# A ring of eight places for expert weights, and twelve zero products ahead of the down products of further blocks

## The edit

The ring places and the spare places become one ring of eight double places: chunk number c of the whole sequence (six per expert) goes to place c mod 8 and waits for the chunk eight before it. As 24 chunks fill the ring three times, the loops of all engines take four experts per pass instead of two, and what was indexed by `u` now is by `u % 2` where it has two copies. Both mixtures are changed so. In the further blocks of the second experts, twelve zero products stand between the wait for the transposed activations and the down products.

```diff
 CHUNK = 2
 CHUNKS = 12 // CHUNK
 SPARES = 4 // CHUNK
+PLACES = CHUNKS + SPARES
+UNROLL = 4
 SCRATCH = 2048
 TWO_PI = 2 * np.pi
 SIN2PI = 6.283185
...
 
         full = [sem(f"ring_full{s}") for s in range(RING)]
         freed = sem("ring_freed")
-        part_full = {n: [sem(f"moe{n}_chunk_full{d}") for d in range(CHUNKS)] for n in (1, 2)}
-        spare_full = {n: [sem(f"moe{n}_spare_chunk_full{d}") for d in range(SPARES)] for n in (1, 2)}
+        place_full = {n: [sem(f"moe{n}_place_full{p}") for p in range(PLACES)] for n in (1, 2)}
 
         def slot_ap(i, shape):
             v = ring[:, i % RING, 0:int(np.prod(shape))]
             return v.rearrange("p (a b) -> p a b", b=shape[1])
 
-        def chunk_ap(at, d):
-
-            s = (at + d * CHUNK) % RING
+        def place_ap(at, p):
+
+            if p >= CHUNKS:
+                return spare[p - CHUNKS]
+            s = (at + p * CHUNK) % RING
             return ring[:, s:s + CHUNK, :].rearrange("p a b -> p (a b)")
 
         def weights(eng, key):
...
         def run_experts(eng, n, further, first, begin=lambda *_: None):
 
 
-            with eng.Fori(0, E // GROUP[n] // 2) as it:
-                for u in range(2):
-                    g = it * 2 + u
+            with eng.Fori(0, E // GROUP[n] // UNROLL) as it:
+                for u in range(UNROLL):
+                    g = it * UNROLL + u
                     more = eng.value_load(tabI[0:1, 0, bass.ds(g, 1)], min_val=0, max_val=MAXB[n] - 1)
                     before = eng.value_load(tabI[0:1, 1, bass.ds(g, 1)], min_val=0, max_val=E * (MAXB[n] - 1))
                     begin(it, u, g)
...
                 name, part = ("gate", "up", "down")[d * CHUNK // 4], d % (4 // CHUNK)
                 return A["moe_w_" + name][bass.ds(group * (4 // CHUNK) + part, 1)].rearrange("e p c -> p (e c)")
 
-            def moe1_chunk(group, d):
-                sp.dma_start(chunk_ap(moe1_at, d), moe1_source(group, d)).then_inc(part_full[1][d], 16)
-
-            def moe1_spare(group, d):
-                sp.dma_start(spare[d], moe1_source(group, d)).then_inc(spare_full[1][d], 16)
+            def moe1_chunk(group, u, d):
+                p = (u * CHUNKS + d) % PLACES
+                sp.dma_start(place_ap(moe1_at, p), moe1_source(group, d)).then_inc(place_full[1][p], 16)
 
             s1, s2 = S[1, "first"], S[2, "first"]
 
-            def free1(d, groups):
+            def used1(d, groups):
                 sp.wait_ge((gates_used, s1["hidden"], s1["down"])[d * CHUNK // 4], groups)
+
+            def moe1_next(it, u, d):
+                before = u * CHUNKS + d - PLACES
+                used1(before % CHUNKS, it * UNROLL + before // CHUNKS + 1)
+                moe1_chunk(it * UNROLL + u, u, d)
 
             for d in range(CHUNKS):
                 sp.wait_ge(freed, moe1_at + (d + 1) * CHUNK - RING)
-                moe1_chunk(0, d)
+                moe1_chunk(0, 0, d)
             sp.wait_ge(filled, nth(filled, ("mod columns", 5)))
-            for d in range(SPARES):
-                moe1_spare(1, d)
-            for d in range(SPARES, CHUNKS):
-                free1(d, 1)
-                moe1_chunk(1, d)
-            with sp.Fori(1, E // 8) as it:
+            for u in range(1, UNROLL):
                 for d in range(CHUNKS):
-                    free1(d, it * 2 - 1 if d < SPARES else it * 2)
-                    moe1_chunk(it * 2, d)
-                for d in range(SPARES):
-                    sp.wait_ge(gates_used, it * 2)
-                    moe1_spare(it * 2 + 1, d)
-                for d in range(SPARES, CHUNKS):
-                    free1(d, it * 2 + 1)
-                    moe1_chunk(it * 2 + 1, d)
+                    if u == 1 and d < SPARES:
+                        moe1_chunk(u, u, d)
+                    else:
+                        moe1_next(0, u, d)
+            with sp.Fori(1, E // GROUP[1] // UNROLL) as it:
+                for u in range(UNROLL):
+                    for d in range(CHUNKS):
+                        moe1_next(it, u, d)
             for i in range(n1, len(chunks)):
                 key, src, shape = chunks[i]
                 at = index[key]
                 if at - RING < front2_at:
-                    d = (at - RING - moe1_at) % RING // CHUNK
-                    free1(d, E // 4 - 1 if d < SPARES else E // 4)
+                    last = E // GROUP[1] * CHUNKS - PLACES + (at - moe1_at) % RING // CHUNK
+                    used1(last % CHUNKS, last // CHUNKS + 1)
                 else:
                     sp.wait_ge(freed, n1 + at - RING - front2_at + 1)
                 sp.dma_start(slot_ap(at, shape), src).then_inc(full[at % RING], 16)
...
                 w = A["w_gu_2"][bass.ds(e, 1), d] if d < ups else A["w_dn_2"][bass.ds(e, 1), d - ups]
                 return w.rearrange("e p c -> p (e c)")
 
-            def moe2_chunk(e, d):
-                sp.dma_start(chunk_ap(moe2_at, d), moe2_source(e, d)).then_inc(part_full[2][d], 16)
-
-            def moe2_spare(e, d):
-                sp.dma_start(spare[d], moe2_source(e, d)).then_inc(spare_full[2][d], 16)
-
-            def free2(d, experts):
+            def moe2_chunk(e, u, d):
+                p = (u * CHUNKS + d) % PLACES
+                sp.dma_start(place_ap(moe2_at, p), moe2_source(e, d)).then_inc(place_full[2][p], 16)
+
+            def used_by2(d, experts):
 
                 ups = 8 // CHUNK
                 if d == ups - 1:
...
                 else:
                     sp.wait_ge(used2, experts * (CHUNKS - 2) - (CHUNKS - 2) + (d + 1 if d < ups else d))
 
+            def moe2_next(it, u, d):
+                before = u * CHUNKS + d - PLACES
+                used_by2(before % CHUNKS, it * UNROLL + before // CHUNKS + 1)
+                moe2_chunk(it * UNROLL + u, u, d)
+
             for d in range(CHUNKS):
                 sp.wait_ge(freed, min(n1 + moe2_at + (d + 1) * CHUNK - RING - front2_at, len(chunks)))
-                moe2_chunk(0, d)
+                moe2_chunk(0, 0, d)
             sp.wait_ge(emptied, nth(emptied, ("O", 2, 15)))
-            for d in range(SPARES):
-                moe2_spare(1, d)
-            for d in range(SPARES, CHUNKS):
-                free2(d, 1)
-                moe2_chunk(1, d)
-            with sp.Fori(1, E // 2) as it:
+            for u in range(1, UNROLL):
                 for d in range(CHUNKS):
-                    free2(d, it * 2 - 1 if d < SPARES else it * 2)
-                    moe2_chunk(it * 2, d)
-                for d in range(SPARES):
-                    free2(d, it * 2)
-                    moe2_spare(it * 2 + 1, d)
-                for d in range(SPARES, CHUNKS):
-                    free2(d, it * 2 + 1)
-                    moe2_chunk(it * 2 + 1, d)
+                    if u == 1 and d < SPARES:
+                        moe2_chunk(u, u, d)
+                    else:
+                        moe2_next(0, u, d)
+            with sp.Fori(1, E // UNROLL) as it:
+                for u in range(UNROLL):
+                    for d in range(CHUNKS):
+                        moe2_next(it, u, d)
             for tt in range(TT):
                 for h in range(2):
                     sp.wait_ge(madeV, nth(madeV, ("out", tt, h)))
...
 
             def group_tile(it, u, j, shape):
 
-                d, part = j // CHUNK, j % CHUNK
-                if u == 1 and d < SPARES:
-                    pe.wait_ge(spare_full[1][d], it * 16 + 16)
-                    w = spare[d]
-                else:
-                    pe.wait_ge(part_full[1][d], it * 16 + 16 if d < SPARES else it * 32 + 16 * u + 16)
-                    w = chunk_ap(moe1_at, d)
+                part, at = j % CHUNK, u * CHUNKS + j // CHUNK
+                p = at % PLACES
+                pe.wait_ge(place_full[1][p], it * (16 * UNROLL * CHUNKS // PLACES) + 16 * (at // PLACES) + 16)
+                w = place_ap(moe1_at, p)
                 return w[:, part * SLOT:(part + 1) * SLOT].rearrange("p (a b) -> p a b", b=shape[1])
 
             def hidden_group(it, u, s, xs, first):
...
                     pe.wait_ge(x["spread_onehot"], q + 1)
                     spread_turn(x, ohsM, 1, 0)
                     pe.wait_ge(x["actT"], q + 1)
+                    occupy(7, int(12), True)
                     down_strips(it, u, x)
                     pe.wait_ge(x["ys"], q + 1)
                     pe.wait_ge(x["spread"], q + 1)
...
 
                 def first(it, u, e):
 
-                    hidden2(it, u, s, xsP[:, :, u * SLOTS[2]:(u + 1) * SLOTS[2]])
-                    if u == 0:
-                        pe.wait_ge(s["gather_onehot"], it + 2)
+                    hidden2(it, u, s, xsP[:, :, u % 2 * SLOTS[2]:(u % 2 + 1) * SLOTS[2]])
+                    if u % 2 == 0:
+                        pe.wait_ge(s["gather_onehot"], it * (UNROLL // 2) + u // 2 + 2)
                         gather_half(s, ohgF, 0)
                     pe.wait_ge(s["ys"], e + 1)
                     scatter(s, ysF, ohtF[(u + 1) % 2])
```

(27 more changed lines are left out.)

## The program it belongs to

```python
# first block: 32 experts of width 256, two chosen per token
ys = (silu(xb @ w_gate[e]) * (xb @ w_up[e])) @ w_down[e]
# second block: 32 experts of width 1024, four chosen per token
gu = xe @ w_gu[e] + b_gu[e]
x_glu = minimum(gu[:, :D_FF], 7.0)
x_lin = clip(gu[:, D_FF:], -7.0, 7.0)
act = (x_lin + 1) * (x_glu * sigmoid(1.702 * x_glu))
y = act @ w_dn[e] + b_dn[e]
```

## Where the time went without the edit

| what | value |
|---|---|
| measured times | 1978.81, 1982.6, 1987.2 us |
| profiled execution, its own time | 1975.73 us |
| its span | 1973.9 us |
| TensorE busy | 1793.9 us (91%) |
| DMA queue 1 | 620.09 MB, 76.2% of 16 engines' span |
| chain that ended last | PE 59%, DMA 32%, DVE 3%, issue 3% |
| ten zero products at 998.96 us | 2.34 us |
| down loads of the first experts after 444.64 us | issued at 455.87 us |

### Profiler output for the unedited kernel

The page is one execution under the profiler, slowest core; times in us unless marked ns, Lnnn a source line. Parts: engine busy times, 40 slices in busy tenths (PEclk is TensorE's granted clock), DMA queues, the critical chain, the costliest instruction groups (busy, mean ns, idle before and its releaser), DMA issues.

```text
span 1973.9 us, 27226 instructions
## 1 busy us (share of the span) xinstructions
PE 1793.9 (91%) x10815; PEld 988.7 (50%) x10816; DVE 522.7 (26%) x1208; ACT 394.9 (20%) x912; POOL 51.0 (3%) x109
## 2 busy tenths in 40 slices
PE   7999999986867999899999999998897999989987
PEld 4766777754544667678743333333333333333332
DVE  4685331132212240342541111111111111111112
ACT  3343552021101220433111110011110111101111
POOL 0040000000000010100010000000000000000000
PEclk9999999998978999999999999999999999999999
DMA  9979315439999752423466999999999799999996
GB/s 398 409 268 394 138 65 216 168 150 394 422 411 413 303 109 93 84 59 102 167 261 257 428 427 428 427 429 427 429 427 428 292 427 428 428 428 428 427 428 284
DMA packets 57691, 626.81 MB, mean 318 GB/s; under 512 B 7360, under 2 KB 11456, under 8 KB 13472
## 3 DMA queue, kind: packets, MB, share of 16 engines
q1 hardware_dynamic: 55744, 620.09, 76.2%
q0 software_dynamic: 1584, 4.33, 2.1%
q10 hardware_dynamic: 272, 1.05, 0.1%
HBM read 624.39 MB, written 1.05 MB: 317 GB/s over the span
## 4 chain that ended last, share of the span: by engine, by line
PE 59%; DMA 32%; DVE 3%; issue 3%; ACT 2%; DVEq 0%; SPq 0%; ACTq 0%
PE ps L500 57%; DMA ring<-in_w_gu_dram 27%; DMA ring<-in_moe_w_gate_dram 4%; PE ps L667 2%; DMA ring<-in_w_dn_dram 1%; ACT arena L1549 1%; ACT arena L1720 1%; DMA hN<-in_x_dram 1%; DVE stat L2114 0%; DVE arena L2131 0%; SPq L525 0%; PE ps L663 0%; DVEq L1992 0%; DVE hN L2007 0%; DVE rstd L1963 0%
## 5 line engine op out<-in xcount | busy, mean ns | idle before, releaser
L500 PE MATMUL ps<-ring,arena 128*64 128x512 f32 (+2 forms) x4416 | 734.9, 553 | 97.7 <-DMA ring<-in_w_gu_dram 48.5
L500 PEld LDWEIGHTS ps<-ring,arena 128*64 128x64 f32 (+1 forms) x4416 | 242.6, 128 | 534.6 <-issue 418.0
L500 PE MATMUL ps<-arena 128*32 128x256 f32 (+13 forms) x2434 | 382.6, 452 | 38.3 <-ACT arena L1549 15.5
L500 PEld LDWEIGHTS ps<-arena 128*64 128x64 f32 (+8 forms) x2434 | 171.2, 146 | 225.3 <-issue 157.7
L500 PE MATMUL ps<-hT,ring 128*128 128x256 f32 (+1 forms) x960 | 236.1, 401 | 5.0 <-DVE hT L2040 2.0
L500 PEld LDWEIGHTS ps<-hT,ring 128*128 128x128 f32 x960 | 179.4, 191 | 60.5 <-issue 35.6
L1549 ACT ACTIVATE arena<-ps 128x512 f32<-128x512 f32 (+4 forms) x191 | 104.7, 571 | 312.2 <-PE ps L500 178.2
L2385 DVE TENSOR_SCALAR arena<-ps 128x512 f32<-128x512 f32 (+1 forms) x34 | 23.0, 676 | 509.5 <-PE ps L500 509.5
L1815 ACT ACTIVATE arena<-ps,mod,gain 128x128 f32<-128x128 f32 x176 | 66.1, 458 | 422.4 <-PE ps L500 422.4
L1827 ACT ACTIVATE arena<-arena 128x512 f32<-128x512 f32 (+1 forms) x44 | 25.3, 575 | 567.4 <-DVE arena L2385 375.9
L500 PEld LDWEIGHTS ps<-arena,hN 128*128 128x128 f32 x896 | 104.6, 193 | 32.4 <-issue 18.0
(11 more groups left out here) (306 smaller groups left out, 908.3 us busy)
## 6 DMA issues: line engine op xcount, KB each, us to landing
ring<-in_w_gu_dram SPq DMA_DIRECT2D x96, 2048.0 KB, 25.5
ring<-in_w_dn_dram SPq DMA_DIRECT2D x64, 2048.0 KB, 21.4
arena<-in_w_gu_dram SPq DMA_DIRECT2D x32, 2048.0 KB, 27.3
ring<-dense_dram SPq DMA_DIRECT2D x56, 1024.0 KB, 8.9
ring<-in_moe_w_up_dram SPq DMA_DIRECT2D x16, 2048.0 KB, 15.7
ring<-in_moe_w_down_dram SPq DMA_DIRECT2D x16, 2048.0 KB, 15.0
ring<-in_ada_w_dram SPq DMA_DIRECT2D x24, 1024.0 KB, 18.0
ring<-in_w_mod_dram SPq DMA_DIRECT2D x24, 1024.0 KB, 7.8
```

Source lines behind the costliest of these rows:

```text
L500: ins = nc.tensor.matmul(*a, start=start, stop=stop, **k)
```

## On the chip

Slower: a run takes 7.8% more time than it did.

The kernel after took 2134.78 us (median of four runs, 2130.91 to 2142.18) against 1980.7 us for the kernel before in the same comparison (1976.61 to 1987.2): a ratio of 1.0779, interval 1.0732 to 1.0826. It is 154 us slower, where 26 us faster was forecast.

What follows compares the result with a forecast made beforehand. Around the experts the weight stream was taken to set the pace, so only its idle time could be won: 10 + 7 + 9, about 26 us off 1982.6, giving 1956 us, range 1942 to 1974.

Steps and rivals of the forecast that it cites:

- fewer jumps: First experts' loop: TensorE stands 11.23 us for issue at a pass; fewer jumps may give a little before the last groups.
- the other side: Doubled loop bodies: some 12 us longer instruction stands at more first-expert places and after further blocks; ends at about 1995 us.
- The ring: Both mixtures: places freed sooner restart the weight stream earlier after idling; about 26 us off 1982.6 us in all.
- the forecast was 17 us: Second experts, after further blocks: 10 us gained at the later gap and 7 us at the earlier.
- The two gaps of the stream: Weight stream idles after further blocks, 1050 to 1080 and 1530 to 1560 us: 7 and 10 us to win.
- two chunks: Second experts' load queue: the waiting load takes place 0, freed two chunks sooner, so the restart moves by about 7.4 us.
- this term: First experts: stream restarts after the gates 3.6 us earlier, 1.4 us pause closes, small dips add about 3; 9 us counted.
- The zero products: Second experts' further blocks: twelve products cost 2.8 us at the earlier gap, nothing at the later, inside a 4.78 us wait.

## Review

### Why the prediction was wrong

**The main cause.** The kernel became 7.8% slower because TensorE's loop over the second experts grew from two experts (1465 instructions, counted in the compiled program) to four (3016) and no longer stays in the engine's instruction memory. In the kernel before no packet came on the instruction queue from 1060 to 1900 us, in the kernel after 93 from 1060 to 2060 us. Its code is fetched again in every pass, beside the weight stream. The number that shows it: with that loop alone lengthened, in the kernel before, the time was 2131.63 us, as much as the whole change (2134.78 us). With the whole change kept and only unused code taken out of the loop, to 1583 instructions, it was 1952.61 us. The stands were 153.4 us in the second experts (0.6 before), in place of 53.3 us of waits for weights, and at the clock that was granted after them the products took 61.6 us more (61.1 against the short loop, which has exactly the same products).

The Trainium skill, page "Runtime: NRT & Kernel Launch", section "Instruction fetch mechanics", says that TensorE's instruction memory holds 128 KiB, 2048 instructions, is refilled in blocks of 16 KiB (256 instructions), and that a taken branch out of a window of two such pages stalls the engine. The packets of 16 KB on the instruction queue agree, and so does the stand at the jump. The window of two pages does not: the loops of 1465 and of 1583 instructions jumped back without a stand. On the size the trace differs somewhat: the loop over the first experts before had only 1849 instructions and still stood some 12 us at each pass, with 29 instruction packets moved in 450 to 640 us; 1583 stayed. The measurement decides: the longest loop that stayed here has 1583 instructions, the shortest that did not has 1849. They are loops over different experts, and no run varied the length of one between the two.

**The step that failed.** The prediction had seen the 11 us stand at a pass of the first experts' loop, read it as a price per jump, and took the longer loop for fewer jumps and thus perhaps a small gain. In the first experts that came true (48.3 us of issue from 400 to 700 us instead of 55.9). But the stand belongs to a body that is too long, and the second experts' loop had none because it was short enough. The change carried it over that bound, and the sum had no term for it. The prediction named longer bodies as the other side, but priced it at 1995 us, by some 12 us at more places of the first experts and behind the further blocks, with a chance of 0.04 for slower by over 0.5%. In the second experts' loop, where it had no price, it came out at 22.5 us in the pass looked at and about 19 us in the mean (153.4 / 8), with the clock on top. The slack of TensorE in a pass of four experts is about 4 x (29.4 - 26.6) = 11.2 us, where 29.4 us is the stream's time for 12 MB and 26.6 us TensorE's for an expert where it never waited for weights (1066.89 to 1093.51 us with the short loop); the stands are well above it, so the ring ran full and the stream stopped.

**The ring was sized well.** Forecast was 26 us in all. With the whole change and the short loop of 1583 instructions the span fell by 24.2 us (1973.9 to 1949.7), the median by 25.6 us. For the second experts the forecast was 17 us; from the first product behind the first experts to the end it took 1277.1 us before (1973.9 - 696.81) and 1258.7 with the short loop (1949.7 - 690.98), 18.4 us less. The two gaps of the stream there gave 7.0 and 11.4 us by the bytes that they let through, where 7 and 10 were forecast, and the load that had to wait went 6.2 instead of 13.0 us behind the start of the first block, 6.8 us sooner where two chunks, 7.4 us, were forecast. In the first experts the forecast was 9 us; the traces with the new ring are 5.5 to 10.7 us earlier at that product (686.13 to 691.35 us against 696.81), but a kernel with the old ring (the one with only TensorE's loop lengthened) had it at 702.31, 5.5 us later, so this term is only roughly confirmed. Why the stands there cost no more time with a longer loop: the weight stream is full through those stands (418 GB/s before and 424 after, from 480 to 630 us) and sets the pace, and the old body was too long already.

**The zero products were nearly free,** as forecast: 2.45 us at the earlier further block (2.8 said), none seen at the later one, where they fill the wait for the down weights. There they also hold the granted clock at 0.94 instead of 0.89 and the down products at 3.64 instead of 5.34 us, which was not in the sum. With the short loop, kernels with and without them took 1952.61 and 1950.81 us, within the intervals.

### What to carry to other kernels

Before a loop body is unrolled further, count the instructions of the engine that has most of them, skipped branches included: here 1583 ran without a stand and 1849 did not, and 3016 in place of 1583 turned a gain of 26 us into a loss of 154. An issue stand at a loop's jump, together with packets on the instruction queue in every pass, was here the sign that the body is too long, and the queue's bytes on the page (1.20 to 2.70 MB) show it at a glance. If a ring needs a longer period, take rarely used code out of the loop first; it counts even when it is never executed. The run that shows this simply left code out that other inputs need; moving it elsewhere, so that it can still be reached, was not measured.

### What was not expected of the hardware

- The refetch is dear mainly beside a full stream: 22.5 us in a pass at some 370 GB/s, 6.3 us at some 15 GB/s, for the same code.
- Stands come also inside a pass, at or just behind the place where code is jumped over: in the kernel after, experts without further blocks start with 3.72 and 4.85 us of issue. With the loop of 1583 instructions they are gone; whether the jump or only the length makes them is not separated.
- A ten microsecond stand costs more than its length: the granted clock of a 30 us stretch that holds it is 0.83, and all stands together made the products 61.6 us longer, 40% on top of 153.4.
